# Useless matmuls ahead of the first input transposes and projections, and new places for the steps

## The diff under test

`WARM` gives, for some steps, a number of matmuls that multiply the identity matrix by four copies of itself into the PSUM bank that the step is about to write (its own first matmul starts that bank afresh). They are issued before the step's waits for its operands: 8, 9, 3, 3, 2 and 2 ahead of the transposes of input tiles 2 to 7, 3 and 6 ahead of the first projections of stages 0 and 1, and 1 ahead of one pooling map (`pg`); all other entries are 0. That is 37 matmuls of 128x512. The first projection of a stage now takes its bank ahead of its wait for the transposed tiles. Besides, some places change: those of the input tiles' steps and of the first weight loads as below, and a few entries of the tables of steps, of which two are shown (the others are `xphalo`, `save`, `add`, `asq`, `asc` of odd slots, `ysq` of the output part, and the place of output tile 8, from 25.77 to 26.0884).

```diff
-            tml=0.4572, sml=0.4998, gates=1.2168, tri=1.2821, exp=2.321, ti=1.8588, sqrt=2.5586, scan=2.7157,
-            out=2.6218, xphalo=0.8224, xp=0.3685, xpcopy=1.0225, win=0.9716, pl=2.009, gp=0.4007, mp=0.6519,
+            tml=0.4572, sml=0.4998, gates=1.2168, tri=1.2821, exp=2.321, ti=1.7292, sqrt=2.5586, scan=2.7157,
+            out=2.6218, xphalo=0.8224, xp=0.3685, xpcopy=1.0225, win=0.9716, pl=2.009, gp=0.4619, mp=0.6519,
...
-A_PLACE = [(-0.92, -1.1, -1), (-0.77, -0.95, -0.84), (-0.62, -0.8616, -0.69), (-0.5, -0.66, -0.53), (0.2827,
-           -0.0023, 0), (0.42, 0, 0.2), (0.62, -0.0672, 0.4365), (0.82, 0.1255, 0.5797), (12.3, 10.8, 11.9401),
-           (13.4883, 11.4298, 12.4623), (13.9688, 12.5572, 13.5431), (15.1116, 13.5713, 14.1419)]
-
-
-X_PLACE = [(-0.99,), (-0.737,), (-0.7642,), (-0.6514,)]
-W_PLACE = [(-1.3878,), (-0.87,), (-0.9862,), (-0.5446,)]
+A_PLACE = [(-0.92, -1.1, -1), (-0.77, -0.95, -0.8738), (-0.62, -0.8616, -0.69), (-0.5, -0.66, -0.53), (0.2827,
+           -0.0023, 0), (0.42, 0, 0.2), (0.62, -0.0672, 0.4365), (0.82, 0.3576, 0.5797), (12.004, 10.8, 11.9401),
+           (13.4883, 11.4298, 12.4623), (13.9688, 12.5572, 13.8385), (15.1116, 13.5713, 14.1232)]
+
+
+WARM = dict(atr=[0, 0, 8, 9, 3, 3, 2, 2], xl=[3, 6], gates=[0, 0, 0, 0, 0, 0, 0, 0, 0, 0, 0, 0, 0, 0, 0, 0],
+            pg=[0, 0, 0, 0, 1, 0, 0, 0, 0, 0, 0, 0, 0, 0, 0, 0], o=[0, 0, 0, 0, 0, 0, 0, 0, 0])
+
+
+
+X_PLACE = [(-0.99,), (-0.737,), (-0.7642,), (-0.6152,)]
+W_PLACE = [(-1.3878,), (-1.1294,), (-0.858,), (-0.6342,)]
...
+        def warm(step, i, b):
+
+            for _ in range(WARM[step][i] if i < len(WARM[step]) else 0):
+                pe.matmul(b.rearrange("p (k n) -> p k n", k=4), lhsT=IDB,
+                          rhs=IDB.unsqueeze(1).broadcast_to([128, 4, 128]), start=True, stop=True)
+
         def project(step, it):
             S, c = it
             N = shape(S)[2]
             n, sem, val = chunk(step, it)
+            b = take(step, it)
+            if first_of[S] == (step, it):
+                warm("xl", S, b)
             if first_of[S] == (step, it):
                 if S < 2:
                     pe.wait_ge(s["acp"], max(R("acp", 4 * S + j) for j in range(4)))
@@ -632,7 +646,6 @@
                     for k in ([32] if S == SAMPLE else [4 * S + 2, 4 * S + 3]):
                         i = A_ORDER.index(k)
                         pe.wait_ge(s_ubt[i % 2], 16 * (i // 2 - 3))
-            b = take(step, it)
             ut_v = ut_of(S)
             wv = RING[n % RING_N].rearrange("p (k n) -> p k n", k=8)
             if first_user[n] == (step, it):
@@ -650,8 +663,10 @@
             if step == "atr":
                 i = A_ORDER.index(it)
                 pe.wait_ge(s["idb"], 2)
+                b = take(step, it)
+                warm("atr", it, b)
                 pe.wait_ge(s["asc"], R("asc", it))
-                tb = take(step, it).bitcast(BF16)
+                tb = b.bitcast(BF16)
                 for c in range(8):
                     mm = pe.transpose(out=tb[:, c * 128:(c + 1) * 128], in_=UB[i % 2][:, c * 128:(c + 1) * 128],
                                       identity=IDB)
@@ -661,25 +676,35 @@
             elif step == "gates":
                 S, c = it
                 N = shape(S)[2]
+                b = take(step, it, 0)
+                if S < 2:
+                    warm("gates", 2 * c + S, b)
                 pe.wait_ge(*cast_done(it))
                 pe.wait_ge(s["wgld"], 32)
-                pe.matmul(take(step, it, 0)[:, 0:N], lhsT=wa_v[:, c, :], rhs=xcb_of(it), start=True,
+                pe.matmul(b[:, 0:N], lhsT=wa_v[:, c, :], rhs=xcb_of(it), start=True,
                           stop=True).then_inc(s["gates"], 1)
                 pe.matmul(take(step, it, 1)[:, 0:N], lhsT=wi_v[:, c, :], rhs=xcb_of(it), start=True,
                           stop=True).then_inc(s["gates"], 1)
             elif step == "pg":
                 S, c = it
                 N = shape(S)[2]
+                b = take(step, it)
+                if S < 2:
+                    warm("pg", 2 * c + S, b)
                 pe.wait_ge(s["wp"], 1)
                 pe.wait_ge(s["pl"], R("pl", S, c // 2))
-                pe.matmul(take(step, it)[:, 0:N], lhsT=wpool_v[:, c // 2, c % 2 * 128:(c % 2 + 1) * 128],
+                pe.matmul(b[:, 0:N], lhsT=wpool_v[:, c // 2, c % 2 * 128:(c % 2 + 1) * 128],
                           rhs=pl_of((S, c // 2)), start=True, stop=True).then_inc(s["pg"], 1)
             elif step == "o":
                 S, j = A_TILES[c_tiles[it]]
+                b = take(step, it, 0)
+                if j == 0:
+                    warm("o", S, b)
                 pe.wait_ge(s["add"], R("add", S, 7))
                 pe.wait_ge(s["woutld"], 16 * 8)
                 for hf in range(2):
-                    b = take(step, it, hf)
+                    if hf:
+                        b = take(step, it, 1)
                     for kc in range(8):
                         mm = pe.matmul(b, lhsT=mg_of(S)[:, kc, j * 128:(j + 1) * 128],
                                        rhs=wout_v[:, kc, hf * 512:(hf + 1) * 512], start=(kc == 0), stop=(kc == 7))
```

More of the change, by code:

```diff
@@ L34 @@
            tml=0.3345, sml=0.6459, gates=1.0469, tri=1.1435, exp=1.3756, ti=1.3871, sqrt=1.6583, scan=2.4459,
-           out=2.9391, xphalo=0.4693, xp=0.8226, xpcopy=0.9192, win=1.2352, pl=1.4276, gp=0.1847, mp=0.8491,
+           out=2.9391, xphalo=0.5758, xp=0.8226, xpcopy=0.9192, win=1.2352, pl=1.4276, gp=0.1847, mp=0.8491,
            tgp=0.8161, pg=1.0488, tmp=0.8496, smp=1.0074, spg=1.0572, add=1.2893, atr=-0.0235, asq=-3.5054,
@@ L43 @@
                   atr=1.1192, asq=-3.6563, asc=0.3171, a2=2.3535, xcb=0.424)
-ODD_FIRST = dict(halo=-0.2436, xl=0.0674, copy=0.2415, save=1.2831, gl=0.0998, conv=0.2148, ml=0.2126, tgl=0.1658,
+ODD_FIRST = dict(halo=-0.2436, xl=0.0674, copy=0.2415, save=1.508, gl=0.0998, conv=0.2148, ml=0.2126, tgl=0.1658,
                  tml=0.2851, sml=0.7939, gates=1.0654, tri=1.2667, exp=1.3411, ti=1.4098, sqrt=1.586, scan=2.2619,
                  out=2.9899, xphalo=0.9016, xp=0.7232, xpcopy=0.9192, win=1.2352, pl=1.6402, gp=0.2045, mp=0.8184,
-                 tgp=0.7931, pg=0.2006, tmp=0.8496, smp=0.9729, spg=1.0712, add=1.1622, atr=-0.0003, asq=-3.2599,
+                 tgp=0.7931, pg=0.2006, tmp=0.8496, smp=0.9729, spg=1.0712, add=1.1251, atr=-0.0003, asq=-3.2427,
                  asc=-1.2278, a2=1.2953, xcb=0.6036)
 OUT = dict(pb=0.6792, o=0.5879, cadd=0.6414, cast=0.8853, csq=1.0667, cpow=1.7403, t=1.1566, pgm=2.3824,
-           th=2.4169, f=2.3859, gate=2.53, res=2.5499, ysq=2.942, ypow=3.1639, fin=3.5446, store=3.7573)
+           th=2.4169, f=2.3859, gate=2.53, res=2.5499, ysq=2.9622, ypow=3.1639, fin=3.5446, store=3.7573)
 L_STEPS = (("halo", "pool"), ("xl", "pe"), ("copy", "act"), ("save", "pool"), ("gl", "pe"), ("conv", "dve"),
```

## The program it belongs to

```python
u = rmsnorm(x, norm_mix)
xl, gl, xp, gp, ml, mp = split(u @ w_in)                 # 1024 -> 5632 columns
xc = causal_conv(xl)                                     # depthwise, width 4
h  = rg_lru(xc)                                          # two block-diagonal gates, then a scan over time
a  = h * silu(gl)
b  = (multi_pool(xp) @ w_pool + b_pool) * pool_scale * silu(gp)
x  = x + (sigmoid(ml) * a + sigmoid(mp) * b) @ w_out
x  = x + sigmoid(rmsnorm(x) @ w_ple_gate) * (p @ w_ple)
y  = rmsnorm(x)
```

## Baseline

| what | value |
|---|---|
| device time, median of 3 runs | 1000.99 us (1000.42 to 1026.52) |
| profiled execution, device time | 1001.47 us |
| its span on the slowest core | 999.9 us |
| TensorE (PE) matmul busy | 952.7 us, 95% |
| VectorE (DVE) busy | 834.2 us, 83% |
| ScalarE (ACT) busy | 696.5 us, 70% |
| GpSimd (POOL) busy | 526.6 us, 53% |
| PE's share of the chain that ended last | 77% |

### Profiler output for the unedited kernel

How to read it: one execution, slowest core, us unless ns; L and a number is a source line. 1 busy time by engine, 2 the same in 40 slices (tenths; PEclk the granted TensorE clock), 3 DMA queues, 4 the chain that set the end, 5 groups by cost and what they waited for, 6 DMA issues and landing times.

```text
span 999.9 us, 20339 instructions; the slowest of 8 cores (992.1 to 999.9 us)
## 1 busy us (share of the span) xinstructions
PE 952.7 (95%) x4640; PEld 440.2 (44%) x4640; DVE 834.2 (83%) x1188; ACT 696.5 (70%) x1187; POOL 526.6 (53%) x773
## 2 busy tenths in 40 slices
PE   4799798989999999999999999999999999999996
PEld 2344343334444454444444444444444444444432
DVE  3488979987699999898788988799879998887956
ACT  5476757686677778777777778677778676677643
POOL 4266757664375553434454745465546456443642
PEclk9999999999999999999999999999999999999998
DMA  8978898974568947586655757646565555655344
GB/s 221 200 141 183 177 243 197 212 217 151 144 173 255 200 137 205 161 236 158 188 176 153 217 141 224 198 141 178 165 189 163 167 151 147 148 180 147 123 126 133
DMA packets 144885, 176.64 MB, mean 177 GB/s; under 512 B 79361, under 2 KB 83969, under 8 KB 144770
## 3 DMA queue, kind: packets, MB, share of 16 engines
q1 hardware_dynamic: 136706, 160.67, 56.1%
q0 software_dynamic: 8064, 14.68, 9.7%
HBM read 143.50 MB, written 29.12 MB: 173 GB/s over the span
## 4 chain that ended last, share of the span: by engine, by line
PE 77%; DVE 9%; issue 6%; ACT 4%; DMA 2%; POOL 2%; DVEq 0%; SPq 0%; ACTq 0%; POOLq 0%
PE psum L641 49%; PE psum L684 11%; PE psum L694 11%; PE psum L704 3%; DVE wk L930 2%; DMA win_bf<-wr 2%; PE psum L666 1%; PE psum L668 1%; PE psum L675 1%; DVE wk L962 1%; DVE ub L905 1%; POOL mg L1174 1%; DMA xs<-xp 1%; DVE wk L1017 1%; DVE wk L950 1%
## 5 line engine op out<-in xcount | busy, mean ns | idle before, releaser
L641 PE MATMUL psum<-ut,wr 128*128 128x512 bf16 x2816 | 646.8, 383 | 8.7 <-ACT ut L728 2.8
L641 PEld LDWEIGHTS psum<-ut,wr 128*128 128x128 bf16 x2816 | 275.5, 99 | 339.2 <-issue 25.4
L930 DVE SCALAR_TENSOR_TENSOR wk<-psum,cvec,wk 128x511 f32<-128x511 f32 (+2 forms) x192 | 143.6, 748 | 24.8 <-ACT convh L750 5.6
L1225 POOL TENSOR_TENSOR xrt<-xrt 128x1024 f32<-128x1024 f32 x29 | 67.3, 2321 | 115.5 <-DVE xrt L1046 115.5
L684 PE MATMUL psum<-wout,mg 128*128 128x512 bf16 x512 | 117.2, 383 | 2.7 <-POOL mg L1208 2.7
L694 PE MATMUL psum<-wpg,u2t 128*128 128x512 bf16 x528 | 119.3, 379 | 0.0
L1174 POOL TENSOR_TENSOR mg<-wk 128x512 bf16<-128x512 f32 x64 | 96.2, 1503 | 12.2 <-PE psum L684 11.9
L1208 POOL TENSOR_TENSOR mg<-mg,wk 128x512 bf16<-128x512 bf16 x64 | 79.0, 1234 | 42.6 <-DVE wk L1024 41.6
L744 ACT ACTIVATE wk<-psum,cvec 128x512 f32<-128x512 f32 x64 | 49.7, 777 | 46.3 <-DVE wk L946 24.2
L822 ACT ACTIVATE wk<-psum 128x512 f32<-128x512 f32 x64 | 38.1, 595 | 59.6 <-PE psum L641 59.5
L684 PEld LDWEIGHTS psum<-wout,mg 128*128 128x128 bf16 x512 | 50.3, 99 | 64.3 <-issue 5.9
(11 more groups left out here) (159 smaller groups left out, 1476.9 us busy)
## 6 DMA issues: line engine op xcount, KB each, us to landing
wr<-win_bf SPq DMA_DIRECT2D x264, 256.0 KB, 3.4
xrt<-xp SPq DMA_DIRECT2D x32, 512.0 KB, 4.1
xs<-xp SPq DMA_DIRECT2D x30, 512.0 KB, 5.1
yp<-xrt SPq DMA_DIRECT2D x28, 512.0 KB, 3.9
wr<-w_in POOLq DMA_DIRECT2D x44, 256.0 KB, 8.2
win_bf<-wr SPq DMA_DIRECT2D x44, 256.0 KB, 6.4
xrt<-w_ple_gate SPq DMA_DIRECT2D x8, 512.0 KB, 6.3
p<-pp SPq DMA_DIRECT2D x32, 128.0 KB, 3.9
```

The costliest lines, as they stand in the source:

```text
L641: mm = pe.matmul(b[:, 0:N], lhsT=wv[:, kc, :], rhs=ut_v[:, kc, :], start=(kc == 0), stop=(kc == 7))
L930: dve.scalar_tensor_tensor(out=acc[:, j:N], in0=bank("xl", it)[:, 0:N - j], scalar=w, in1=acc[:, j:N], op0=ALU.mult, op1=ALU.add).then_inc ...
L1225: pool.tensor_tensor(out=x, in0=x, in1=tgc_of(it), op=ALU.add).then_inc(s["resp"], 1)
```

## Expected

The prediction took TensorE to bound the steady stages. Early savings of at most 4.9 us, less 1 us of lateness and 1 us of margin, left 2.9 us: 1001.0 to 998.1 us, range 992.5 to 1003.

## Measured

The edit hardly moved the run time (-0.25%).

The kernel after the change takes 998.22 us (median of 14 runs), the kernel before 1000.43 us (median of 14 runs on the same chip). The ratio is 0.9975, with a 95% interval of 0.9963 to 0.9987: a small gain, clear of the noise.

What follows compares the result with a forecast made beforehand.

Steps and rivals of the forecast that it cites:

- time gained early reaches the end: Steady stages, TensorE busy all 100 us between 300 and 400 us: time gained ahead carries through if other engines move up.
- The gain of 3.04 us on the first 16 projection matmuls: First two projections on the chain: 16 matmuls go from 6.50 us to 3.46 us at the fast rate.
- The 8 matmuls of a later projection: A later early projection on the chain: 2.82 us falls to 1.73 us at the fast rate, 1.09 us saved.
- Two tiles of transposes: The fourth tile's transposes and those at 35.18 us on the chain: 0.40 us saved on each.
- One microsecond of lateness: Ahead of the third and fourth transposes: 17 useless matmuls overfill gaps of 2.84 and 1.85 us, costing 1 us.
- places elsewhere: Relaid places outside the early stretch: neighbours changing order, worth nothing where TensorE is always busy.
- The microsecond set aside for loads that come no earlier: Margin on the way to the end: 1 us of the 3.9 us left is lost to loads coming no earlier.
- The rival: Useless matmuls stay at 406 ns, delay the fourth tile 2.2 us; engines behind TensorE set the next stage: 1003.2 us.

## Afterwards

### Why the prediction was right

The forecast was a gain of 2.9 us, 998.1 us; measured were 998.22 us, 2.2 us less in the medians, and a ratio of 0.9975. The main cause is the one forecast: matmuls without use bring TensorE to its full rate ahead of the first projections and mostly keep it there. With the 37 useless matmuls and none of the new places the kernel takes 0.9964 of the time before (0.9946 to 0.9982), the first 24 projection matmuls take 5.34 us instead of 7.28, the next 8 1.89 us instead of 3.18, and the first gate matmul starts at 39.46 us instead of 43.06. With the new places and no useless matmuls the ratio is 0.9990, with 1 inside the interval.

The Trainium skill, page "TensorE: Matmul & The Clock Gate", Part 1, says that TensorE's clock is throttled by default and that activity releases it, and it gives 426.7 and 215.7 ns from start to start of matmuls of 512 columns at the two clocks. The trace agrees: 32 projection matmuls at the full rate took 6.91 us, 216 ns each, and the first 8 useless matmuls on core 5, which start at 14.31 us and are followed by transposes at 17.73 us, took about 427 ns each.

Point by point:

- That time gained early reaches the end, since the middle is bound by TensorE, held: 2.2 us at the first gate matmul, 2.2 us in the medians. In the five other kernels with useless matmuls, 1.6 to 3.6 us at the first gate matmul left 1.1 to 3.3 us in the mean span of the cores, about two thirds of it or more.
- The gain of 3.04 us on the first 16 projection matmuls was sized too large. It was read from the slowest core, where 24 matmuls took 8.21 us; over the cores with complete records they took 7.28 us, and 5.34 at best, which saves 1.9 us. In the whole change a core at half clock makes the mean 5.62.
- The 8 matmuls of a later projection were to save 1.09 us. With the useless matmuls alone they saved 1.29 us; in the whole change 0.84 us, as two cores still ran them at half clock. Two tiles of transposes were to save 0.40 us each: the fourth did (1.01 to 0.61 us on all cores), the seventh saved 0.31 us in the mean, for the same two cores.
- One microsecond of lateness was charged to the 8 and 9 useless matmuls ahead of the third and fourth transposes. The size is right and the cause is mostly another. The fourth transposes start 0.95 us later in the whole change (19.13 to 20.08 us), but only 0.20 us later with the useless matmuls alone; with the first four weight loads alone put back in the whole change it is 0.25 us, so most of it goes with the order of these loads.
- That places elsewhere, where TensorE is always busy, are worth nothing held as far as it was tried: all new places together give a ratio of 0.9990. The order of the first four weight loads, which the forecast did not look at, costs time. With these loads at their new places the useless matmuls bring the first gate to 40.63 us, at the old ones to 39.46, and they shorten the mean span by 2.08 and 3.31 us. With only these loads put back, the whole change takes 0.9961 of the time before and not 0.9975, a step inside the noise.
- The microsecond set aside for loads that come no earlier had no row behind it, and no more than about half of it was lost behind the first gate matmul in any of the kernels with useless matmuls. It stood in for the oversized first term: with the sizes measured in the whole change (1.66 us on the first 24 matmuls, 0.84 us on the next 8, 0.40 and 0.31 us on the transposes, less 0.95 us of lateness) the sum is 2.26 us without it. So the mechanism was right, but that 998.1 and 998.22 us agree so closely is luck: one term too large and a margin without a source cancel, and the kernel before took 1000.43 us beside the change and not the 1001.0 us that the sum started from.
- The rival, useless matmuls that stay slow and only hold up the fourth tile so that nothing is won, failed on its first condition: the first 8 took 3.62 us (core 5), but the next 9 took 2.11.

What was not forecast is that the 37 matmuls are two measures. The forecast took the slow 8 matmuls near 36 us for more of the slow beginning. They ran mostly at a granted half clock: before the change every core was granted half its clock for a while between 30 and 40 us, behind gaps of TensorE. With only the first 17 useless matmuls, those ahead of the third and fourth transposes, half clock stays on all 8 cores; with only the other 20, which stand behind the fourth transposes, it is left on one; with all 37 and the old places on none.

### What to carry to other kernels

Where TensorE starts and stops at a kernel's beginning, try filling its waits with matmuls whose result nobody reads, both ahead of the first long run of matmuls and in the gaps after it: here the two places saved mostly different things, and the savings did not add up. Size them from the gap and the slow rate, on all cores and not on the slowest alone. When a change also moves other work, try the parts apart: here the new order of the first four weight loads gave back, in the point values, over a third of what the matmuls won (a ratio of 0.9979 with it against 0.9964 without, and a mean span shortened by 2.08 against 3.31 us). For differences of some tenths of a per cent, read the mean span of all cores over many runs and a fixed early matmul, beside the slowest core's time.

### What the runs showed of the hardware

- The granted clock in the records does not show the slow beginning. In the kernel before it reads 1.00 from 20 to 30 us on core 4, while 16 matmuls of 512 columns come 406 ns apart in the mean; the later stretch, 0.67 from 35 to 40 us on the same core, does show. The rate must be read from the matmuls themselves. The Trainium skill, page "TensorE: Matmul & The Clock Gate", section "Seeing it yourself", warns that the trace's clock events are not fully to be trusted; the 406 ns agree with that.
- In the profiled execution of the kernel before, 5 of 8 cores were granted half their clock once more around 950 us, behind a gap of TensorE of about 2 us; in the profiled executions of the seven other kernels no core was. The order of work there is the same, and why it came is open. First a core of the kernel before with it, core 4, then one without, core 3:

```profile
952.86 8.75 PE L684 MATMUL psum<-wout,mg 128*128 128x512 bf16 x32 [2.03 <-POOL mg L1208]
...
951.41 7.07 PE L684 MATMUL psum<-wout,mg 128*128 128x512 bf16 x32 [2.03 <-POOL mg L1208]
```

  On core 4 it made these 32 matmuls 1.7 us longer, beside a gain of 2.2 us in all. How often it comes in executions without a profile is not known, so it may have a part in any difference from the kernel before. The gain does not hang on it: between two profiled executions without it, the new places alone and the whole change, the mean span of the cores falls from 996.5 to 993.9 us. Such a stretch is a warning against reading a difference of 0.2% from one pair of profiles.
- With one more weight load in flight beside the first four input tiles, the fourth tile's statistics waited for their input on about half of the cores (19 of 40, against 0 of 24 without it).
